# Splitting the first transfers, the last weight chunk and the output store of a two-layer trunk differently

### What is the reference?

```python
def conformer_conv(x, norm_g, w_in, b_in, dw, dw_b, ln_g, ln_b, w_out, b_out):
    h = rms_norm(x, norm_g)
    u = h @ w_in + b_in                      # 1024 -> 2048
    a, gate = jnp.split(u, 2, axis=-1)
    u = a * jax.nn.sigmoid(gate)
    u = causal_depthwise_conv(u, dw, 31 taps) + dw_b
    u = jax.nn.silu(layer_norm(u, ln_g, ln_b))
    return u @ w_out + b_out

def sq_relu_mlp(x, norm_g, w_up, w_down):    # 1024 -> 4096 -> 1024
    h = rms_norm(x, norm_g)
    return jnp.square(jax.nn.relu(h @ w_up)) @ w_down

x = x + conformer_conv(x, ...);      x = x + sq_relu_mlp(x, ...)   # layer 0
x = x + swa_sink_attention(x, ...);  x = x + sq_relu_mlp(x, ...)   # layer 1, window 128, 16 heads
```

### What does the change do?

x and chunk 0 are sent in three parts (k-tiles 0 and 1, 2 and 3, 4 to 7) and not in four. Chunk 1 is laid out in HBM and SBUF as all its value columns and then all its gate columns, and goes out as two transfers, the gate columns first; TensorE waits for each half on its own. The last chunk of the kernel goes out as two transfers, one for each of its k-tiles, with a wait for the second ahead of the second k-tile. The second half of the output rows is stored from ScalarE's queue, the first half from SyncE's as before.

```diff
--- before.py
+++ after.py
@@ -84,7 +84,7 @@
 UP_ORDER = (0, 2, 1, 3)
 
 
-FIRST_PARTS = 4
+FIRST_PARTS = (0, 2, 4)
 SPLIT_AT = {1: 3, 2: 4, 3: 5, 4: 6, 5: 7}
 FIRST_CHUNKS = 4
 BEHIND_STACK = (1, 1, 1, 1, 1, 1, 0, 1)
@@ -274,13 +274,14 @@
         O_ROWS = PS[7]
         TURNED_X = (PS[3], PS[2])
 
-        x_landed = [sem(f"x_landed{q}") for q in range(FIRST_PARTS)]
-        first_landed = [sem(f"first_landed{q}") for q in range(FIRST_PARTS)]
+        x_landed = [sem(f"x_landed{q}") for q in range(len(FIRST_PARTS))]
+        first_landed = [sem(f"first_landed{q}") for q in range(len(FIRST_PARTS))]
         params_landed, consts_landed, taps_landed, bias_landed = (sem("params_landed"), sem("consts_landed"),
                                                                  sem("taps_landed"), sem("bias_landed"))
         ain_hi, ain_lo = sem("ain_hi"), sem("ain_lo")
         gate_right, value_right = sem("gate_right"), sem("value_right")
         turns_landed, ones_ready = sem("turns_landed"), sem("ones_ready")
+        gate_landed, last_landed = sem("gate_landed"), sem("last_landed")
         w_landed = [sem(f"w_landed{s}") for s in range(N_PLACES)]
         w_hi_done = sem("w_hi_done")
         w_split = [sem(f"w_split{s}") for s in range(SPLIT_RING)]
@@ -375,12 +376,10 @@
 
         @block.sync
         def _(sp):
-            part = CHUNK // FIRST_PARTS
-            for q in range(FIRST_PARTS):
-                ks = slice(q * KT // FIRST_PARTS, (q + 1) * KT // FIRST_PARTS)
-                sp.dma_start(XIN[:, ks, :], x_t[:, ks, :]).then_inc(x_landed[q], 16)
-                sp.dma_start(raw(0)[:, q * part:(q + 1) * part],
-                             w_all[0][:, q * part:(q + 1) * part]).then_inc(first_landed[q], 16)
+            for q, (k0, k1) in enumerate(zip(FIRST_PARTS, FIRST_PARTS[1:] + (KT,))):
+                sp.dma_start(XIN[:, k0:k1, :], x_t[:, k0:k1, :]).then_inc(x_landed[q], 16)
+                sp.dma_start(raw(0)[:, k0 * PAIR:k1 * PAIR],
+                             w_all[0][:, k0 * PAIR:k1 * PAIR]).then_inc(first_landed[q], 16)
 
             def chunk(c):
                 before = BEFORE[c]
@@ -394,7 +393,9 @@
                     sp.wait_ge(tile_mm, used(before))
                 sp.dma_start(raw(c)[:], w_all[c]).then_inc(w_landed[PLACE[c]], 16)
 
-            chunk(1)
+            for j, landed_by in ((1, gate_landed), (0, w_landed[PLACE[1]])):
+                cols = slice(j * CHUNK // 2, (j + 1) * CHUNK // 2)
+                sp.dma_start(raw(1)[:, cols], w_all[1][:, cols]).then_inc(landed_by, 16)
             sp.dma_start(DW[:], dw_rows).then_inc(taps_landed, 16)
             sp.dma_start(CON[:, 4 * P:N_CONST], consts[:, 4 * P:N_CONST]).then_inc(consts_landed, 16)
             for dst, src in ((OHOT, onehot), (RELB, rel_bias)):
@@ -412,20 +413,26 @@
                     chunk(c)
                     c += 1
             sp.dma_start(CON[:, 0:4 * P], consts[:, 0:4 * P]).then_inc(turns_landed, 16)
-            for c in range(c, CHUNKS):
+            for c in range(c, CHUNKS - 1):
                 chunk(c)
+            c = CHUNKS - 1
+            sp.wait_ge(tile_mm, used(BEFORE[c]))
+            for kk, landed_by in enumerate((w_landed[PLACE[c]], last_landed)):
+                cols = slice(kk * WIDE, (kk + 1) * WIDE)
+                sp.dma_start(raw(c)[:, cols], w_all[c][:, cols]).then_inc(landed_by, 16)
             sp.wait_ge(y_done, 1)
             sp.dma_start(out[0:OWN, 0:WIDE // 2], OUT[0:OWN, :]).then_inc(out_done, 16)
-            sp.dma_start(out[0:OWN, WIDE // 2:WIDE], OUT[OWN:P, :]).then_inc(out_done, 16)
             sp.wait_ge(out_done, 32)
 
         @block.tensor
         def _(pe):
             def raw_pair(c):
-                return raw(c)[:].rearrange("p (k n) -> p k n", k=KT)
+                if c == 1:
+                    return raw(c)[:].rearrange("p (j k n) -> p k j n", j=2, k=KT)
+                return raw(c)[:].rearrange("p (k j n) -> p k j n", k=KT, j=2)
 
             def plain(bank, c, j, k, operand, width, start, stop):
-                return pe.matmul(bank[:, 0:width], raw_pair(c)[:, k, j * P:(j + 1) * P], operand, start=start,
+                return pe.matmul(bank[:, 0:width], raw_pair(c)[:, k, j, :], operand, start=start,
                                  stop=stop)
 
             def plain_tile(c, j, bank, operand, width):
@@ -463,6 +470,8 @@
                 wide = raw(c)[:].rearrange("p (k n) -> p k n", k=KW)
                 for kk in range(KW):
                     k = k0 + kk
+                    if c == CHUNKS - 1 and kk == KW - 1:
+                        pe.wait_ge(last_landed, 16)
                     for h in range(2):
                         mm = pe.matmul(bank[h * OWN:(h + 1) * OWN, :], operand[:, k, :],
                                        wide[:, kk, h * 512:(h + 1) * 512], start=k == first, stop=k == last)
@@ -486,13 +495,15 @@
                 gate, value = PS[2 * (m % 2) + 1], PS[2 * (m % 2)]
                 if m == 0:
                     def first_k(k):
-                        if k % (KT // FIRST_PARTS) == 0:
-                            pe.wait_ge(first_landed[k // (KT // FIRST_PARTS)], 16)
+                        if k in FIRST_PARTS:
+                            pe.wait_ge(first_landed[FIRST_PARTS.index(k)], 16)
                         pe.wait_ge(ac_done, k + 1)
 
                     plain_by_k(c, [value, gate], AC, WU, first_k)
                     continue
-                if m < PLAIN_IN:
+                if m == 1:
+                    pe.wait_ge(gate_landed, 16)
+                elif m < PLAIN_IN:
                     landed(pe, c)
                 else:
                     pe.wait_ge(*split_of(c))
@@ -514,6 +525,7 @@
                 if m >= 2:
                     pe.wait_ge(value_scaled, m - 1)
                 if m < PLAIN_IN:
+                    landed(pe, c)
                     plain_tile(c, 0, value, AC, WU)
                 else:
                     split_tile(c, 0, value, [t[:] for t in AIN])
@@ -736,8 +748,8 @@
                 act.activation(hi_of(c)[:], raw(c)[:], ACT.Copy).then_inc(w_hi_done, 1)
 
             for k in range(KT):
-                if k % (KT // FIRST_PARTS) == 0:
-                    act.wait_ge(x_landed[k // (KT // FIRST_PARTS)], 16)
+                if k in FIRST_PARTS:
+                    act.wait_ge(x_landed[FIRST_PARTS.index(k)], 16)
                 act.activation(SQ[:, k, :], XIN[:, k, :], ACT.Square).then_inc(sq_done, 1)
             act.wait_ge(params_landed, 16)
             for k in range(KT):
@@ -935,6 +947,8 @@
                 if g >= 1:
                     relu_rows(g - 1)
             relu_rows(FF // WIDE - 1)
+            act.wait_ge(y_done, 1)
+            act.dma_start(out[0:OWN, WIDE // 2:WIDE], OUT[OWN:P, :]).then_inc(out_done, 16)
 
         @block.vector
         def _(dve):
@@ -960,8 +974,8 @@
             step(dve, dve.memset(RVT[:], NEG))
             dve.wait_ge(params_landed, 16)
             for k in range(KT):
-                if k % (KT // FIRST_PARTS) == 0:
-                    dve.wait_ge(x_landed[k // (KT // FIRST_PARTS)], 16)
+                if k in FIRST_PARTS:
+                    dve.wait_ge(x_landed[FIRST_PARTS.index(k)], 16)
                 dve.tensor_scalar(AC[:, k, :], XIN[:, k, :], par("conv_g", k), None, ALU.mult).then_inc(ac_done, 1)
             for width in (4, 2, 1):
                 dve.wait_ge(sq_done, KT)
@@ -1313,6 +1327,7 @@
     w_qkv = a["w_qkv"][0]
     up, down = a["w_up"], a["w_down"]
     chunks = pairs(w_in, *[(c, D + c) for c in range(0, D, P)])
+    chunks[1] = chunks[1].reshape(P, KT, 2, P).transpose(0, 2, 1, 3)
     chunks += pairs(a["conv_w_out"][0], *[(c, c + P) for c in range(0, D, PAIR)])
     chunks += pairs(up[0], *[(c, c + P) for c in range(0, FF, PAIR)])
     for c in range(0, D, PAIR):
```

### What does the profiler show before the change?

One profiled execution on the slowest core, in us unless ns is written; L12 is line 12 of the kernel. 1 busy time (PEld: TensorE's weight loads), 2 busy tenths in 40 slices (PEclk: granted clock), 3 DMA queues, 4 the chain that ended last, 5 costly groups with the idle time before them and its releaser, 6 DMA issues.

```text
span 353.4 us, 6026 instructions; the slowest of 8 cores (348.8 to 353.4 us)
## 1 busy us (share of the span) xinstructions
PE 335.6 (95%) x2444; PEld 274.5 (78%) x2444; DVE 180.9 (51%) x299; ACT 149.7 (42%) x254; POOL 81.4 (23%) x92
## 2 busy tenths in 40 slices
PE   0999999989999999999999999999999999999984
PEld 0998888877999999999999999999768633333321
DVE  1575765225467998889887574755257300101000
ACT  2533433327446666666673646453238513111000
POOL 0054264535001684444453001010110000000000
PEclk9999999999999999999999999999999999999999
DMA  7959969549999999976985958565999999999991
GB/s 150 331 174 206 287 207 229 156 130 268 317 352 346 343 349 334 343 238 178 293 300 213 318 198 247 199 240 207 296 318 345 338 337 345 345 349 345 339 311 52
DMA packets 20091, 96.06 MB, mean 272 GB/s; under 512 B 2352, under 2 KB 8416, under 8 KB 9312
## 3 DMA queue, kind: packets, MB, share of 16 engines
q1 hardware_dynamic: 18256, 94.23, 81.7%
q10 hardware_dynamic: 1776, 1.42, 2.1%
q0 software_dynamic: 32, 0.02, 0.0%
HBM read 91.78 MB, written 0.29 MB: 261 GB/s over the span
## 4 chain that ended last, share of the span: by engine, by line
PE 86%; DMA 11%; DVE 1%; issue 0%; ACT 0%; SPq 0%; DVEq 0%
PE bank L451 34%; PE bank L453 15%; PE bank L428 13%; PE bank L467 11%; DMA w_raw<-in_w_all 9%; PE bank L479 6%; DMA w_raw_in_hi<-in_w_all 2%; PE bank L674 1%; PE bank L651 1%; PE bank L680 1%; PE bank L700 0%; PE bank L644 0%; DVE bank L1049 0%; PE bank L619 0%; PE bank L532 0%
## 5 line engine op out<-in xcount | busy, mean ns | idle before, releaser
L952 DVE TENSOR_TENSOR w_lo<-w_raw,w_hi 128x1024 fp32r<-128x1024 f32 x74 | 92.2, 1274 | 28.3 <-ACT w_hi L736 28.2
L736 ACT ACTIVATE w_hi<-w_raw 128x2048 fp32r<-128x2048 f32 x37 | 70.6, 1909 | 19.8 <-PE bank L453 17.3
L451 PE MATMUL bank<-operand,w_hi 128*128 128x384 f32 x256 | 73.8, 363 | 0.0
L451 PE MATMUL bank<-hidden,w_hi 128*128 128x384 f32 x256 | 73.5, 360 | 0.0
L453 PE MATMUL bank<-hidden,w_lo 128*128 128x192 f32 x256 | 64.4, 251 | 0.0
L453 PE MATMUL bank<-operand,w_lo 128*128 128x192 f32 x256 | 64.0, 250 | 0.0
L453 PEld LDWEIGHTS bank<-hidden,w_lo 128*128 128x128 f32 x256 | 49.1, 192 | 0.0
L453 PEld LDWEIGHTS bank<-operand,w_lo 128*128 128x128 f32 x256 | 48.9, 191 | 0.0
L451 PEld LDWEIGHTS bank<-hidden,w_hi 128*128 128x128 f32 x256 | 48.1, 188 | 0.0
L451 PEld LDWEIGHTS bank<-operand,w_hi 128*128 128x128 f32 x256 | 48.0, 188 | 0.0
L1250 POOL TENSOR_TENSOR hidden<-relu_squared,hidden 128x192 fp32r<-128x192 f32 x32 | 32.7, 1033 | 59.9 <-ACT hidden L809 59.9
(11 more groups left out here) (198 smaller groups left out, 389.7 us busy)
## 6 DMA issues: line engine op xcount, KB each, us to landing
w_raw<-in_w_all SPq DMA_DIRECT2D x68, 1024.0 KB, 11.9
w_raw_in_lo<-in_w_all SPq DMA_DIRECT2D x7, 1024.0 KB, 18.2
w_raw_in_hi<-in_w_all SPq DMA_DIRECT2D x7, 1024.0 KB, 15.7
stack<-glu SPq DMA_DIRECT2D x30, 110.0 KB, 3.6
w_raw_in_residual<-in_w_all SPq DMA_DIRECT2D x2, 1024.0 KB, 23.8
w_raw_in_hi<-in_w_all SPq DMA_DIRECT2D x4, 256.0 KB, 7.8
residual<-in_x_t SPq DMA_DIRECT2D x4, 222.0 KB, 8.0
squares<-bias_scratch ACTq DMA_DIRECT2D x2, 384.0 KB, 9.9
```

The source lines that it names most:

```text
L451: pe.matmul(bank[:, 0:2 * width], wh[:, kk, js], operand.rearrange("p h t -> p (h t)"), start=start, stop=False)
L736: act.activation(hi_of(c)[:], raw(c)[:], ACT.Copy).then_inc(w_hi_done, 1)
L952: ins = dve.tensor_tensor(out=lo_of(c)[:, cols], in0=raw(c)[:, cols], in1=hi_of(c)[:, cols].bitcast(F32), op=ALU.subtract)
```

### How fast was the old version?

| what | value |
|---|---|
| median time, 3 runs | 355.08 us |
| the profiled execution's own time | 355.2 us |
| its span on the slowest core (core 6) | 353.4 us |
| spans of the 8 cores | 348.8 to 353.4 us |
| TensorE busy, share of the span | 335.6 us, 95% |
| VectorE, ScalarE, GpSimd busy | 51%, 42%, 23% |
| weights and x moved by the hardware queue q1 | 94.23 MB, 81.7% of 16 DMA engines' span |
| chain that ended last: TensorE, DMA | 86%, 11% |
| of the chain: the DMA stream ahead of the last matmuls | 32.69 us, from 314.52 |
| GB/s from 314 to 344 us | 335, DMA share 1.00 |
| first weights' wait of TensorE | 8.7 us, once |
| matmul records begun in 1.6 us from 8.6, 10.2, 11.8 and 13.4 us | 4, 5, 7, 11 (granted clock 1.00 in each) |

### What was predicted before the run?

The kernel was taken as bound by TensorE once the first weights are there, and by the weight stream at the end. Gains of 0.1 + 0.5 + 0.5 = 1.1 us off 355.08 gave 354.0 us, range 352.5 to 355.2 us.

### What happened to the run time?

New time over old: 0.9968, so close to no change.

The kernel after took 353.2 us (median of 18 runs, 352.45 to 374.58) against 354.52 us for the kernel before (18 runs, 353.31 to 376.42). In some runs the cores of one die or of both ran at a lower granted clock and took longer, as in the one of 374.58 us, and every ratio in this document is of the other runs. The ratio is 0.9968 with a 95% interval of 0.9958 to 0.9978, so 1.1 us came off (0.8 to 1.5), worked out as 0.32% of 354.52 us.

What follows compares the result with a forecast made beforehand.

Steps and rivals of the forecast that it cites:

- 0.5 us at the last weight chunk: End: first half landing over a microsecond earlier lets TensorE fill its 0.50 us idle; last matmul ends 0.50 us sooner.
- 0.5 us at the two output stores: End: ScalarE issues the second store at once, so about 0.58 us between issues goes, less a little: 0.5 us.
- 0.1 us at the start: Start: gate columns of chunk 1 land 1.5 us sooner but find TensorE still on chunk 0; 0.1 us gained.
- The two terms at the end: End of kernel: 0.5 us from filling TensorE's idle time at the last chunk, 0.5 us from issuing the second store at once.
- a queue that lay idle: End: a little deducted from the stores' 0.58 us because ScalarE's queue had been idle, leaving 0.5 us.
- The merged third part of chunk 0: Start: k-tile 4 lands later, about when TensorE comes to it (some 13.4 us); may cost up to 0.5 us.

### Why was the prediction right, and where two of its terms were not?

The time was forecast at 354.0 us from 355.08 us, 1.1 us less; 1.1 us less was measured (ratio 0.9968, interval 0.9958 to 0.9978). The time itself was 353.2 us, 0.8 us below the forecast, in part because the kernel before came to 354.52 us over more runs and not to 355.08 us. The forecast's sum was 0.5 us at the last weight chunk, 0.5 us at the two output stores and 0.1 us at the start. The two terms at the end were off in opposite directions, by 0.2 us too little and 0.3 us too much. So the end was the right place, but that the total came out to a tenth of a microsecond is in part luck.

**Main cause: TensorE no longer stops ahead of the last weight chunk.** The last chunk now lands as two halves. With these halves alone in the kernel before, the ratio was 0.9974 (0.9961 to 0.9987), 0.9 us off. With all of the change but these halves it was 1.0007 (0.9991 to 1.0024), nothing off that could be measured. So this part carries the gain, by both ways of asking. In the profile before, TensorE stood 0.45 to 0.71 us ahead of the last chunk on seven of the eight cores. After, its matmuls ran over the last two chunks without a gap on six; on cores 5 and 6, which ended early, they still lost some 0.3 us to the second half (the last 22 records took 5.18 us on core 5, where 22 records without a gap took 4.89 us before).

**The last chunk: the mechanism was right, the size too small.** The forecast took the 0.50 us that TensorE idled between the last two chunks as the gain. The stretch from the landing of the last chunk but one to VectorE's start went from 4.44 to 3.71 us, 0.73 us. Beside the idle time there was the run-in and run-out of a piece of matmuls: two pieces of 8 records took 1.94 us each, one piece of 16 took 3.65 us, so that 0.23 us (2 x 1.94 - 3.65) went with the gap, and 0.50 + 0.23 = 0.73 us. The forecast had taken the busy time of 1.94 us as if it would stay. The starts alone say the same: on the slowest core the weight load for the last weights came 2.49 us behind that for the last chunk but one (2.44 us before), so they landed no sooner. But from there to VectorE's start it took 1.22 us and not 1.99 us, as half the records were left.

**The stores: the step that failed.** The forecast said that of the 0.58 us between the two issues about 0.5 us would go from the path. The stretch from VectorE's start to the span's end shrank by 0.20 us, from 4.13 to 3.93 us in the mean of the cores, and made alone the two stores moved the mean of all spans by 0.14 us, with a ratio of 0.9997 (0.9981 to 1.0013). The issue did move up by 0.58 us, but the landing did not follow by as much: one behind the other from SyncE's queue each store took 2.3 to 2.4 us, at once SyncE's took 2.4 to 2.5 and ScalarE's 2.7 to 2.8 us. With both put on ScalarE's queue, one behind the other, it was 2.3 to 2.4 us again, so the cost is in going at once and not in that queue (all of them landing times from the issue). The little that the forecast took off for a queue that lay idle is shown by no run. The Trainium skill (DMA: Bandwidth & Descriptors, Issuing engines are not separate DMA queues) says that DMAs started by different engines run on the same 16 DMA engines and interleave, and that starting them from several engines saves only the time of initiating them. The trace agrees as far as it goes: the second issue came 0.58 us sooner, and of this saving only 0.20 us, a third, reached the end of the span.

**The start: about right on the time, by too narrow a reading.** The forecast gave it 0.1 us, as TensorE on core 6, the slowest, was still at work on the first weight chunk (chunk 0) when the second (chunk 1) landed. That was true of core 6 and not of the chip: in the same execution of the kernel before TensorE waited for chunk 1 on cores 2, 4 and 7, for 0.18, 1.89 and 0.78 us, and it began chunk 0 anywhere from 5.55 to 8.69 us. These waits are gone in the profile after, and not by the split of chunk 1 alone: with x and chunk 0 in three parts alone, chunk 1 was issued at 3.54 to 5.12 us instead of 4.82 to 7.30 us, and no core waited for it either. Yet the time moved little: 0.9993 (0.9978 to 1.0008) for the split of chunk 1 alone, 1.0002 (0.9988 to 1.0017) for the three parts alone, and 1.0007 (0.9991 to 1.0024) for both with the two stores. The merged third part of chunk 0, whose k-tile 4 comes later and for which the forecast feared up to 0.5 us, did make TensorE wait, on cores 3, 5 and 6 of the profile after for 0.70, 0.98 and 0.69 us, but not on the slowest core, and no loss of time was measured. For the split of chunk 1 alone the mean of all cores' spans fell by 0.54 us, the slowest core's by 0.18 us (standard errors 0.12 and 0.2 us); in the kernel with all but the last chunk's halves the mean fell only by 0.14 us, the stores included. Whether a core that leaves the first chunks sooner ends sooner was not settled; the interval of the change less the halves allows some 0.3 us for the start and the stores together.

### What carries over to other kernels?

Where a kernel ends on a stream that sets its pace, as this one does, the size of the last transfer is the size of the work that is left when it lands: halve it, and look for the pieces of matmuls that then join, as the gap and the run-in and run-out of a piece both go. Two stores of 128 KB at the end, 0.58 us apart and 2.3 us long, gained only 0.20 us from a second issuing engine; count the landing of the last one, not its issue. And where the time is that of the slowest of eight cores, read the waits of all of them before a step is priced from one, and price what it brings to the slowest, not to the mean.

### What did the runs show of the hardware?

Behind a wait of TensorE the granted clock fell on two cores of the kernel before, and on one of them the work behind it took longer. On core 4 of the kernel before TensorE idled 1.89 us ahead of chunk 1, and the windows view of that core (us, then busy time of each engine with its count of records, granted clock, DMA share, GB/s) shows the fall:

```profile
15.00:16.90 1.90, 0.04 (x1) 0.00 (x0) 1.15 (x4) 1.23 (x4) 0.00 (x0) 1.00 1.03 275
16.90:18.50 1.60, 1.58 (x7) 1.55 (x8) 0.00 (x0) 0.00 (x0) 0.82 (x1) 0.85 1.02 318
18.50:20.00 1.50, 1.50 (x5) 1.37 (x5) 1.00 (x1) 1.46 (x2) 1.09 (x1) 0.50 0.98 322
20.00:22.00 2.00, 2.00 (x8) 1.87 (x8) 1.52 (x4) 0.75 (x2) 0.04 (x1) 0.64 0.86 328
22.00:24.00 2.00, 2.00 (x13) 2.00 (x12) 1.35 (x3) 0.00 (x0) 1.44 (x2) 1.00 0.13 53
```

The granted clock stood at 1.00 (2.4 GHz) up to the end of the wait, at 0.50 (1.2 GHz) from 18.5 to 20 us, and at 1.00 again from 22 us. The 28 records of chunk 1 behind the norm's sum took 6.99 us on this core and 5.42 us on the others, 1.57 us more. The waits of 0.18 and 0.78 us on cores 2 and 7 left the same 28 records at 5.42 us. On core 3 the clock fell to 0.50 from 13 to 15 us, behind a wait of 2.38 us inside chunk 0. Length alone doesn't decide it: with the two stores alone changed, core 5 waited 1.64 us for chunk 1, and its 28 records took 5.43 us. At the end of the kernel after, core 4 idled 1.89 us again (to 344.60 us), and the clock stayed at 1.00 to the last matmul. What decides it was not found.

The first weights also landed at very different times on cores that do the same: TensorE began chunk 0 between 5.55 and 8.69 us in one execution of the kernel before, and between 5.96 and 8.64 us after. They came to the matmul behind chunk 1 between 22.11 and 25.19 us before, and between 22.03 and 23.79 us after. The mean of the cores moves from execution to execution too: 23.62 us before, but 23.37 us with the stores alone changed and 23.05 us with the last chunk's halves alone, though both leave the start as it was. A core that began early mostly waited again inside chunk 0, up to 2.38 us on core 3 before.
